# Half of the first weights through idle buffers and three engines' casts, and the second tile turned by DMA, in an eight-core decoder layer

## The diff under test

Only items 0 to 23 still come by casting DMAs. Items 24 to 49 are loaded as float32 by SP's queue into 14 pieces of SBUF that stand idle then (the second four row buffers, the places of the out items, the second turned tile, the second norm row, the probabilities and the queries), ten of them a first or second time in turn as they come free, and are cast into their place by GpSimd, ScalarE and VectorE in the gate steps of tile 0, at most one or two an engine and step. The rows of tile 1 are loaded behind item 47 and ahead of items 48 and 49. Tile 1 is normalised from gate step 6 on and behind the gate steps, and is turned by DMA as the later tiles are; TensorE turns tile 0 alone. The first four row blocks come over two queues (0 and 2 on SP's, 1 and 3 on ScalarE's) with the norm row behind row block 0; the first casting group is issued after row block 2 has landed, the others after the fourth root, and VectorE takes the first variances and norms two by two.

```diff
--- before.py
+++ after.py
@@ -20,14 +20,22 @@
 I_GATE = 18
 I_OUT = 42
 NI = 50
-
-GROUPS = [(0, 2), (2, 4), (4, 6)] + [(6 + 3 * c, 9 + 3 * c) for c in range(12)] + [(42, 46), (46, 50)]
 NPAIR = 22
 RB = 6
 I_WD = 18
 DUMMIES = 32
-NPE = 2
+GROUPS = [(0, 2), (2, 4), (4, 6)] + [(6 + 3 * c, 9 + 3 * c) for c in range(6)]
+
+
+
+I_STAGED = 24
+STAGE = dict(zip(range(I_STAGED, NI), ("R0", "R1", "R2", "R3", "W0", "W1", "W2", "W3", "N0", "N1", "G1", "P0", "P1", "Q0",
+                                       "R0", "R1", "R2", "R3", "N0", "N1", "G1", "P0", "P1", "Q0", "G1", "P0")))
+CASTS = [dict(pool=[24], act=[25], dve=[26, 27]), dict(pool=[28], act=[29], dve=[30, 31]),
+         dict(pool=[32], act=[33], dve=[34, 35]), dict(pool=[36], act=[37], dve=[38, 39]),
+         dict(pool=[40], act=[41], dve=[42, 43]), dict(pool=[44], act=[45], dve=[46]),
+         dict(pool=[47], act=[48], dve=[49]), dict(pool=[], act=[], dve=[])]
 C_BIAS = 0
 C_CW = 34
@@ -38,12 +46,8 @@
-TURN_AT = (4, 5, 6, 6)
-
-
-
-BY_ACT = [(0, 0), (0, 1), (0, 2), (0, 3), (0, 4), (0, 6)] + [(1, i) for i in range(8)]
-BY_DVE = [(0, 5), (0, 7)]
+BY_ACT = (0, 1, 2, 3, 4, 6)
+BY_DVE = (5, 7)
 def bias_col(i):
@@ -51,13 +55,18 @@
     return C_BIAS + (i if i < I_GATE else I_GATE + 2 * ((i - I_GATE) // 3) + (i - I_GATE) % 3)
-def group_of(i):
-    return [g for g, (a, b) in enumerate(GROUPS) if a <= i < b][0]
+def stage_use(i):
+
+    return len([j for j in range(I_STAGED, i + 1) if STAGE[j] == STAGE[i]])
+
+
+def stage_before(i):
+
+    return [j for j in range(I_STAGED, i) if STAGE[j] == STAGE[i]][-1] if stage_use(i) > 1 else None
 def psum_order(ntiles):
-    assert ntiles > NPE
     order = [("tr", 0, i) for i in range(8)]
     def scores(t, qb):
@@ -78,9 +87,6 @@
         for s in range(4):
             for hh in range(2):
                 order.append(("o", t, s, hh))
-                for i in range(4):
-                    if t + 1 < NPE and 2 * s + hh == TURN_AT[i]:
-                        order += [("tr", t + 1, 2 * i), ("tr", t + 1, 2 * i + 1)]
     assert len(order) % 2 == 0
     for t in range(ntiles):
         order += [("f", t, m) for m in range(44)]
...
@@ -267,6 +278,30 @@
                 return tap0, 44 * t + key[2] + 1
             return d_add, 8 * t + 2 * key[2] + key[3] + 1
+        def cast(i):
+
+            if i < I_STAGED:
+                return w_in[[g for g, (a, b) in enumerate(GROUPS) if a <= i < b][0]], 16
+            for name, done in (("pool", cast_pool), ("act", cast_act), ("dve", cast_dve)):
+                mine = [j for c in CASTS for j in c[name]]
+                if i in mine:
+                    return done, mine.index(i) + 1
+
+        def stage(i):
+
+            kind, k = STAGE[i][0], int(STAGE[i][1])
+            if kind == "R":
+                return rows[4 + k][:]
+            if kind == "G":
+                return g_row[1][:]
+            if kind == "W":
+                units = wA[:, I_OUT + 2 * k:I_OUT + 2 * k + 2, :]
+            elif kind == "N":
+                units = nT[1][:, 4 * k:4 * k + 4, :]
+            else:
+                units = PT[k] if kind == "P" else QT
+            return units.rearrange("p i n -> p (i n)").bitcast(F32)
+
         sq_order = [(1, 0, s_) for s_ in range(4)]
         for t_ in range(ntiles):
             if t_ + 1 < ntiles:
@@ -287,6 +322,18 @@
             n = 4 * (t + phase * ntiles) + s
             return n % 8, n // 8 + 1
+        def square_at(t, c):
+
+            if t == 0:
+                return c - 6 if c >= 6 else None
+            return c // 2 if c % 2 == 0 else None
+
+        def norm_at(t, c):
+
+            if t == 0:
+                return 0 if c == 7 else None
+            return c // 2 if c % 2 == 1 else None
+
         def pcs_of(t, qb):
             return (1,) if t == 0 and qb == 0 else (0, 1)
@@ -309,7 +356,7 @@
                 def weights(t, i):
                     if t == 0:
-                        e.wait_ge(w_in[group_of(i)], 16)
+                        e.wait_ge(*cast(i))
                     return wA[:, i, :]
                 def feature_item(t, i, key):
@@ -383,12 +430,12 @@
                             e.matmul(ps[:, 7 * 512:8 * 512], zb[:, 0:128], zb[:, 512:1024], start=True, stop=True)
                 for t in range(ntiles):
-                    if t < NPE:
-                        e.wait_ge(tr_act, len([b for b in BY_ACT if b[0] <= t]))
-                        e.wait_ge(tr_dve, len([b for b in BY_DVE if b[0] <= t]))
+                    if t == 0:
+                        e.wait_ge(tr_act, len(BY_ACT))
+                        e.wait_ge(tr_dve, len(BY_DVE))
                     else:
                         for s in range(4):
-                            e.wait_ge(turned[s], 16 * (t - NPE + 1))
+                            e.wait_ge(turned[s], 16 * t)
                     for g in range(5):
                         feature_item(t, g, ("q", t, g))
                     w = weights(t, 5)
@@ -420,8 +467,8 @@
                             e.wait_ge(convT_done, 4 * t + 4)
                         chain(("bC", t, c), out, [(w[:, (4 + g) * 128:(5 + g) * 128], convT[:, g, :]) for g in range(4)])
                     if t == 0:
-                        e.wait_ge(w_in[group_of(I_OUT)], 16)
-                        e.wait_ge(w_in[group_of(I_OUT + 7)], 16)
+                        for i in range(I_OUT, I_OUT + 8):
+                            e.wait_ge(*cast(i))
                     def wout(s, hh):
                         return [(mergedT[:, kc, s * 128:(s + 1) * 128], wA[:, I_OUT + kc, hh * 512:(hh + 1) * 512])
@@ -444,13 +491,10 @@
                         key = ("o", t, s, hh)
                         out = open_bank(key)
                         chain(key, out, wout(s, hh))
-                        for i in range(4):
-                            if t + 1 < NPE and 2 * s + hh == TURN_AT[i]:
-                                turn(t + 1, i)
                 for t in range(ntiles):
                     for s in range(4):
-                        e.wait_ge(turned[s], 16 * (t + ntiles - NPE + 1))
+                        e.wait_ge(turned[s], 16 * (t + ntiles))
                     for m in range(44):
                         g = t * NPAIR + m // 2
                         e.wait_ge(ring_in[g % RB], 16 * (g // RB + 1))
@@ -522,10 +566,17 @@
                     e.wait_ge(ln_done, gq + 1)
                     e.activation(out=tp, in_=tp, func=AF.Exp, scale=-1.0).then_inc(den_done, 1)
-                e.dma_start(out=g_row[0][:], in_=gr_d[0]).then_inc(g_in[0], 16)
+                for s in (1, 3):
+                    e.dma_start(out=rows[s][:], in_=x_d[s * 128:s * 128 + 128, :]).then_inc(row_in[s], 16)
                 e.dma_start(out=cst[:], in_=cst_d).then_inc(cst_in, 16)
                 e.wait_ge(consts, 1)
                 e.activation(out=sk[:, 0:1], in_=mhalf[:, 0:1], func=AF.Exp).then_inc(sk_done, 1)
+
+                def cast_item(i):
+                    e.wait_ge(stage_in[STAGE[i]], 16 * stage_use(i))
+                    if i >= I_OUT:
+                        e.wait_ge(*cast(28 + (i - I_OUT) // 2))
+                    e.activation(out=wA[:, i, :], in_=stage(i), func=AF.Copy).then_inc(cast_act, 1)
                 def turned_act(t, i):
@@ -535,14 +586,10 @@
                     e.activation(out=nT[t % 2][:, k:k + 4, s * 128:(s + 1) * 128], in_=bank(key).rearrange("p (k n) -> p k n", k=4),
                                  func=AF.Copy).then_inc(tr_act, 1)
-                def turned_rows(t):
-                    for s in range(4):
-                        squares1(t, s)
-                    for tt, i in BY_ACT:
-                        if tt == t:
-                            turned_act(t, i)
-
-                turned_rows(0)
+                for s in range(4):
+                    squares1(0, s)
+                for i in BY_ACT:
+                    turned_act(0, i)
                 e.wait_ge(cst_in, 16)
                 e.wait_ge(sk_done, 1)
                 e.activation(out=sk[:], in_=cc(C_SK, 4), func=AF.Exp).then_inc(sk_done, 1)
@@ -586,10 +633,14 @@
                             e.wait_ge(*filled(key))
                             e.activation(out=tmps[:, (2 * c + half) % 6, :], in_=bank(key), func=AF.Sigmoid,
                                          bias=cc(bias_col(I_GATE + 3 * c + half)), scale=1.0).then_inc(sig_done, 1)
-                        if NPE <= t + 1 < ntiles and c % 2 == 0:
-                            squares1(t + 1, c // 2)
-                    if t + 1 < NPE:
-                        turned_rows(t + 1)
+                        if t == 0:
+                            for i in CASTS[c]["act"]:
+                                cast_item(i)
+                        if t + 1 < ntiles and square_at(t, c) is not None:
+                            squares1(t + 1, square_at(t, c))
+                    if t == 0:
+                        squares1(1, 2)
+                        squares1(1, 3)
                     for s in range(4):
```

(158 more changed lines are left out.)

## The program it belongs to

```python
xn = rms_norm(h, mix_norm[l])
proj = jnp.einsum("bsd,dp->bsp", xn, w_in[l]) + b_in[l]
q, k, v, cb, cc, cx, ga, gc = jnp.split(proj, splits, axis=-1)
attn = sliding_window_attention(q, k, v, sinks[l])            # 8 query heads, 2 KV heads, window 128
conv = cb * causal_depthwise_conv(cc * cx, conv_w[l])         # 3 taps
merged = (jax.nn.sigmoid(ga) * jnp.einsum("bsc,cd->bsd", attn, w_attn_branch[l])
          + jax.nn.sigmoid(gc) * jnp.einsum("bsc,cd->bsd", conv, w_conv_branch[l]))
h = h + jnp.einsum("bsd,de->bse", merged, w_out[l])
hn = rms_norm(h, ffn_norm[l])
up = causal_depthwise_conv(jnp.einsum("bsd,df->bsf", hn, w_up[l]), ffn_conv_w[l])
gate, val = jnp.split(up, 2, axis=-1)
h = h + jnp.einsum("bsf,fd->bsd", jax.nn.silu(gate) * val, w_down[l])
return rms_norm(h, final_norm)
```

## Where the time went without the edit

| | before |
|---|---|
| median of 3 runs | 1694.27 us (1693.83 to 1937.59) |
| profiled execution, its own time | 1695.71 us |
| its span, slowest core (core 0); all cores | 1693.8 us; 1689.6 to 1693.8 us |
| TensorE busy | 1667.3 us, 98% |
| VectorE, ScalarE, GpSimd busy | 942.9, 720.6, 512.5 us |
| share of TensorE on the chain that ended last | 94% |
| on the same chain, the casting weight transfers / the loads of x | 2% / 1% |
| casting queue: packets, MB, share of 16 engines | 7472, 30.41, 11.5% |
| weights in, one casting issue: KB read, us to landing | 768.0, 19.6 |

### Profiler output for the unedited kernel

The page is one execution under the profiler, slowest core; times in us unless marked ns, Lnnn a source line. Parts: engine busy times, 40 slices in busy tenths (PEclk is TensorE's granted clock), DMA queues, the critical chain, the costliest instruction groups (busy, mean ns, idle before and its releaser), DMA issues.

```text
span 1693.8 us, 26591 instructions; the slowest of 8 cores (1689.6 to 1693.8 us)
## 1 busy us (share of the span) xinstructions
PE 1667.3 (98%) x7970; PEld 757.5 (45%) x8127; DVE 942.9 (56%) x1390; ACT 720.6 (43%) x1405; POOL 512.5 (30%) x669
## 2 busy tenths in 40 slices
PE   8999999999999999999999999999999999999998
PEld 3444444444444444444444444444444444444444
DVE  2445464545545454627737647557377375574773
ACT  4446354444535363534515425335245153352451
POOL 3322323232232313223313414324134143242340
PEclk9999999999999999999999999999999999999999
DMA  9966152544435231466718318256174182371421
GB/s 163 165 171 143 51 150 44 156 63 148 76 118 100 78 104 50 125 211 194 217 50 240 134 71 240 88 158 203 63 225 149 44 255 100 132 216 63 149 88 50
DMA packets 118938, 222.19 MB, mean 131 GB/s; under 512 B 65280, under 2 KB 65536, under 8 KB 118272
## 3 DMA queue, kind: packets, MB, share of 16 engines
q1 hardware_dynamic: 111040, 189.40, 35.5%
q0 software_dynamic: 7472, 30.41, 11.5%
q10 hardware_dynamic: 288, 0.68, 0.2%
HBM read 194.24 MB, written 59.24 MB: 150 GB/s over the span
## 4 chain that ended last, share of the span: by engine, by line
PE 94%; DMA 3%; issue 1%; DVE 1%; POOL 0%; ACT 0%; SPq 0%; POOLq 0%; DVEq 0%; ACTq 0%
PE ps L306 90%; DMA s_wA<-wst 2%; PE ps L348 1%; PE ps L330 1%; DMA s_row<-x 1%; PE ps L356 1%; PE ps L398 1%; DVE s_tmps L837 0%; POOL s_rs L872 0%; ACT s_tmps L628 0%; ACT s_junk L493 0%; DVE s_row L676 0%; POOL s_wA L865 0%; DVE s_xs L659 0%; POOL s_act L933 0%
## 5 line engine op out<-in xcount | busy, mean ns | idle before, releaser
L306 PE MATMUL ps<-s_act,s_wA 128*128 128x512 bf16 x5320 | 1175.7, 379 | 10.5 <-issue 2.4
L306 PEld LDWEIGHTS ps<-s_act,s_wA 128*128 128x128 bf16 x5440 | 528.3, 98 | 653.5 <-issue 25.8
L837 DVE SCALAR_TENSOR_TENSOR s_tmps<-ps,s_cst,s_tmps 128x511 f32<-128x511 f32 x704 | 479.1, 743 | 125.4 <-ACT s_tmps L628 124.0
L306 PE MATMUL ps<-s_wA,s_act 128*128 128x512 bf16 (+1 forms) x1906 | 416.8, 377 | 3.0 <-issue 0.3
L967 POOL TENSOR_TENSOR s_act<-s_tmps 128x512 bf16<-128x512 f32 x176 | 225.4, 1280 | 271.4 <-ACT s_tmps L604 269.7
L306 PEld LDWEIGHTS ps<-s_wA,s_act 128*128 128x128 bf16 x1942 | 189.5, 98 | 227.6 <-issue 5.9
L493 ACT ACTIVATE s_junk<-s_row 128x1024 bf16<-128x1024 f32 (+1 forms) x98 | 101.8, 1039 | 344.0 <-DVE s_row L676 323.4
L628 ACT ACTIVATE s_tmps<-ps,s_cst 128x512 f32<-128x512 f32 x352 | 225.5, 687 | 33.2 <-PE ps L306 32.9
L676 DVE TENSOR_TENSOR s_row<-ps,s_row 128x512 f32<-128x512 f32 x126 | 84.7, 689 | 253.7 <-PE ps L306 248.1
L760 DVE TENSOR_TENSOR s_tmps<-ps,s_tmps 128x512 f32<-128x512 f32 x128 | 88.6, 692 | 205.7 <-PE ps L306 192.9
L872 POOL TENSOR_TENSOR s_rs<-s_rs,s_mhalf 128x1 f32<-128x1 f32 x96 | 69.5, 724 | 362.1 <-DVE s_rs L651 356.7
(11 more groups left out here) (62 smaller groups left out, 514.7 us busy)
## 6 DMA issues: line engine op xcount, KB each, us to landing
s_wA<-wsc SPq DMA_DIRECT2D x176, 512.0 KB, 4.2
s_row<-x SPq DMA_DIRECT2D x32, 512.0 KB, 6.7
hmid<-s_row SPq DMA_DIRECT2D x32, 512.0 KB, 2.7
s_row<-hmid SPq DMA_DIRECT2D x32, 512.0 KB, 8.4
out<-s_row SPq DMA_DIRECT2D x31, 512.0 KB, 2.7
wsc<-wup POOLq DMA_DIRECT2D x11, 1024.0 KB, 9.5
s_wA<-wst POOLq DMA_DIRECT2D x12, 768.0 KB, 19.6
hnorm<-s_xs SPq DMA_DIRECT2D x32, 256.0 KB, 2.6
```

Source lines behind the costliest of these rows:

```text
L306: ins = e.matmul(out, l, r, start=first and i == 0, stop=last and i == n - 1)
L837: e.scalar_tensor_tensor(out=a, in0=bank(("f", t, m))[:, 0:T - lo], scalar=cc(C_FW + m * 3 + kk), in1=a, op0=ALU.mult, op1=ALU.add).then_i ...
```

## Timing with the edit

Change in run time: +0.38%.

| | before | after |
|---|---|---|
| median of 6 executions | 1694.05 us | 1700.74 us |
| ratio, 95% interval | | 1.0038 [1.0027, 1.0049] |
| spans of the 8 cores | 1689.6 to 1693.8 us | 1695.6 to 1699.9 us |
| slowest core | core 0 | core 2 |

The change made the kernel 6.7 us slower, where 5.6 us faster was forecast. All medians here are taken over every execution of a run; without those in which one die was slowed at a lower clock the two kernels took 1693.60 and 1700.55 us, the kernel before 1692.76 and 1692.60 us on the two other chips on which the experiments ran, and no experiment's median moves by more than 0.5 us.

The account below looks back on a forecast made before the run. TensorE, busy for 98% of the span, was taken to carry the kernel, with transfers limiting the change. 1694.3 us less 7.6 gained plus 2 for late items gave 1688.7 us, range 1684.5 to 1694.0.

Parts of the forecast that it names:

- the casts cost nothing by themselves: Gate steps of tile 0: 26 added casts of about 1.1 us, over three engines with room beside 5.2 us of matmuls, cost nothing.
- an uncast item takes as long as a casting one: Weight loads on full queues: an uncast item reads as much, so 26 items need as long as before.
- Late items at the out projections, taken at 2 us: Before tile 0's out projections: items 48 and 49 land near 101 to 104 us, delaying gate step and TensorE; 2 us lost.
- the rows' 6 us: Transfers ahead of items 48 and 49: the second tile's four rows, 2.1 MB, take about 6 us.
- The gain of 1 us at the start: Start of the first tile: bringing the first rows on two queues gains perhaps 1 us.
- The 6.6 us to be won at the step to the second tile: Step from tile 0 to tile 1: taking the turning and its wait off TensorE is worth up to 6.6 us.
- the 1.2 us for the clock: After the wait before the last turns: seven matmuls at 0.43 us each, about 1.2 us more on the way to full rate.
- the 5.4: Out projections to the second tile's first weight load: 5.4 us go to turning on TensorE and its waits.
- The way to the other side: Out projections: uncast items land more slowly, last two after 110 us; TensorE stands some 9 us, lower clock, 1697 us.
- the gains of 7.6 us in that sum: First tile and step to the second: up to 6.6 us at the step plus perhaps 1 us at the start.

## Review

### Why the prediction was wrong

The kernel became 6.7 us slower (1694.05 to 1700.74) because the last two weight items came too late for the out projections of the first tile. From 60 to 100 us the DMA engines are busy without a gap (327 GB/s after, 338 read before), and the change put 2.1 MB of the second tile's rows ahead of those items and began the weights 3.1 us later (14.5 us in place of 11.4 in the median core). TensorE then waited 5.6 us in the median core and ran at the clock's lower level behind the wait. With the second tile's rows cut to a sixteenth of their bytes, in the same order, the wait vanished and the kernel took 1691.39 us; with the last two items only moved ahead of the rows it took 1692.78 us. The start does its part through the same wait: the last item landed at 107.9 us in the median core, at 103.5 with the start put back, at 100.6 with the order put right, and at 98.9 with both.

- **That the casts cost nothing by themselves: held in the gate steps.** After the change the 192 matmuls of the gate steps run without a wait, though GpSimd, ScalarE and VectorE cast 26 items beside them. With the bytes of the rows taken out, tile 0 took 71.02 us from its value projection to the out projections, against 71.59 before. Not counted was that behind the last item its cast now stands on TensorE's path: 1.2 us from landing (109.46) to the first out projection (110.67), 0.71 of them the cast.
- **That an uncast item takes as long as a casting one: held.** 327 GB/s written uncast against 2 x 169 read casting. The Trainium skill, "HBM Reference", Specifications, gives about 358 GB/s as a core's share when both cores of a domain stream; the traces agree in that neither kind came above it from 80 to 100 us (334 and 2 x 173 GB/s).
- **Late items at the out projections, taken at 2 us: the mechanism was right, the size was wrong.** This is the term that turned the sign. The items were put at 101 to 104 us, and the last landed at 107.9 us in the median core and at 109.46 on the slowest; the stage up to the out projections grew by 5.3 us (71.59 to 76.84), and 2.7 us more went behind it by the clock: 8 us where 2 were put. The prediction counted the rows' 6 us and the full transfers and did not add them: in the kernel before the last weights landed at 101.6 us in the median core, and 2.1 MB at 327 GB/s are 6.4 us, which is 108.0. The late start is not in this sum. The item would have come sooner without it (103.5 us), and with both faults out it landed 2.7 us ahead of the last weights of the kernel before, so the closeness of 108.0 to 107.9 is in part luck.
- **The gain of 1 us at the start: wrong in sign.** The value projection of tile 0 came 2.1 us later (30.22 to 32.29). Three things were read past in the diff. VectorE waits for the norm row ahead of its first variance, and behind the first row block that row lands at 11.7 us in the median core in place of 7.2. The first casting group waits for the third row block and goes out at 14.5 us in place of 11.4. And two queues brought the last of the four row blocks no sooner: in the median core the blocks landed at 7.3, 7.8, 13.9 and 12.0 us, before the change at 7.3, 10.8, 12.6 and 14.0. The second and fourth came sooner, but the third, which the norms and the weights wait for, came 1.3 us later. The Trainium skill, "DMA: Bandwidth & Descriptors", Issuing engines are not separate DMA queues, says that transfers interleave on the same 16 engines whichever engine issues them; the trace agrees in this, that rows, norm row and constants together had landed at 14.2 us after and at 14.0 before. With the first 20 us put back alone the kernel took 1695.9 us, and with only the first casting groups sooner 1696.26 us.
- **The 6.6 us to be won at the step to the second tile: mis-sized, and mostly not collected.** The number was read from the slowest core alone, which spent 19.5 us from its first out projection to tile 1; the median core spent 17.42. On that slowest core too it was a little high: to tile 1's value projection it spent 28.52 us where 22.45 are enough, 6.1 us, since most of the 1.2 us for the clock lay already in the 5.4. With no wait the stretch to tile 1 took 13.81 us, so 3.6 us were there to be won in the median core. In the changed kernel 0.9 us was: it took 16.49 us, since on the slowest core 13 matmuls behind the wait took 0.427 us each. The turning left TensorE as forecast; with matmuls put into the wait the stretch took 13.81 us.
- **The way to the other side was near the outcome, by another cause.** It was given as uncast items landing more slowly, the last after 110 us, with 9 us of standing, the lower clock and 1697 us. They did not land more slowly; their place in the order and the late start did it. The last landed by 109.5 us, TensorE stood 5.6 us, and the time was 1700.74 us all the same, since of the gains of 7.6 us in that sum only 0.9 us was there. The lower clock behind the wait was in that sentence and not in the sum of the forecast.

What stays open: 1.0 to 1.3 us between tile 1's value projection and the end, in all kernels with the changed first tile, was not traced to a cause. In the changed kernel 0.5 us of it is in the periods of the later tiles (two of 93.24 us in place of 93.04, say) and 0.7 us behind the last tile's value projection. With both faults taken out the kernel took 1691.71 us, 0.9995 [0.9984, 1.0005] of the one before, so that no gain of the rest is shown.

### What to carry to other kernels

Where a stretch runs at full transfer rate, add up bytes and not latencies, from where the last transfer landed before the change: here 2.0 MB fewer ahead of the last item brought it 8.4 us sooner (6.0 us are the bytes over the rate, about 1 us the chip and the execution, the rest was not traced), and weights that began 3.6 us sooner brought it 4.4 us sooner, however early the consumer's engines were free. Move the loads that nobody needs yet behind those that end a wait, and start the weights before the last input has landed. And read a step's cost from all cores before taking what the slowest one shows as the gain.

### What the hardware showed that was not expected

A wait of 5.6 us on TensorE cost 8.3: on the slowest core 13 matmuls of 128x512 took 0.427 us each behind it. Filling the wait with matmuls of no use took the kernel from 1700.74 to 1697.42 us, and 2.7 us of that lie in the stage behind the wait (16.49 to 13.81).

The same cast of 128x1024 from float32 to bfloat16 on VectorE took two lengths, here in the changed kernel, core 2:

```profile
68.53 2.36 DVE L756 CAST s_wA<-s_row 128x1024 bf16<-128x1024 f32 x2
...
84.75 1.37 DVE L756 CAST s_wA<-s_row 128x1024 bf16<-128x1024 f32 x1 [0.60 <-DMA s_row<-wst]
...
86.29 0.69 DVE L756 CAST s_wA<-s_row 128x1024 bf16<-128x1024 f32 x1 [0.17 <-DMA s_row<-wst]
```

1.37 us and 0.69 us for two items from the same kind of buffer; the two casts in the first line took 0.68 and 1.76 us. GpSimd's took 1.04 us or 1.50. In this core's trace the length goes with the other engine's work: VectorE's eight casts of 0.68 to 0.70 us had none of GpSimd's work beside them or its last 0.46 us, the four of 1.23 to 1.76 us had 0.68 to 1.81 us of it, and GpSimd's two casts of 1.50 us are the ones that ran beside a cast of VectorE. That the two hold each other up fits this and was not tried. It did not decide the outcome: the cast that ended TensorE's wait took 0.71 us.
